# Expert weights read in the layout of the input, in place of a layout packed by slot

**Profile.** The page is one execution under the profiler, slowest core; times in us unless marked ns, Lnnn a source line. Parts: engine busy times, 40 slices in busy tenths (PEclk is TensorE's granted clock), DMA queues, the critical chain, the costliest instruction groups (busy, mean ns, idle before and its releaser), DMA issues.

```text
span 2543.6 us, 27613 instructions
## 1 busy us (share of the span) xinstructions
PE 2012.9 (79%) x11128; PEld 1264.0 (50%) x11128; DVE 872.5 (34%) x1659; ACT 707.4 (28%) x1229; POOL 265.3 (10%) x240
## 2 busy tenths in 40 slices
PE   5999998888977566665666666667879999998998
PEld 3766876667962111111111111116749974657984
DVE  3353476775661000000000000005646542555642
ACT  3243355566431000000000000004434431353531
POOL 2020144435011000000000000001010000120000
PEclk8999899999988887778777787878889998998998
DMA  7644043344656999999999999993415553304552
GB/s 273 208 145 141 27 118 98 92 132 125 198 197 272 428 428 428 429 429 429 428 428 428 429 428 429 428 414 111 140 34 166 191 198 125 133 17 141 183 182 103
DMA packets 186913, 618.99 MB, mean 243 GB/s; under 512 B 9008, under 2 KB 112816, under 8 KB 162240
## 3 DMA queue, kind: packets, MB, share of 16 engines
q1 hardware_dynamic: 174944, 597.93, 60.4%
q10 hardware_dynamic: 9520, 11.54, 1.6%
q0 software_dynamic: 2352, 8.19, 1.0%
HBM read 616.52 MB, written 1.11 MB: 243 GB/s over the span
## 4 chain that ended last, share of the span: by engine, by line
PE 53%; DMA 32%; DVE 8%; ACT 4%; issue 2%; SPq 0%; ACTq 0%; DVEq 0%
DMA ring<-in_w_eup 11%; DMA ring<-in_w_edown 11%; PE bank L484 10%; PE bank L486 10%; PE bank L485 10%; DMA ring<-in_w_egate 10%; PE bank L2020 4%; PE bank L2210 2%; PE bank L2037 2%; PE bank L1059 2%; DVE work L1629 2%; PE bank L573 2%; PE bank L544 2%; PE bank L1174 1%; ACT work L1478 1%
## 5 line engine op out<-in xcount | busy, mean ns | idle before, releaser
L2020 PE MATMUL bank<-ring,work 128*32 128x512 f32 x2048 | 317.4, 752 | 218.9 <-DMA ring<-in_w_eup 138.3
L466 POOL TENSOR_TENSOR ring_parts<-ring,ring_parts 128x512 fp32r<-128x512 f32 x153 | 205.0, 1373 | 1370.4 <-ACT ring_parts L449 1350.7
L2080 DVE TENSOR_TENSOR work<-bank,work 128x512 f32<-128x512 f32 x16 | 11.1, 692 | 892.2 <-PE bank L2020 892.2
L449 ACT CAST ring_parts<-ring 128x2048 fp32r<-128x2048 f32 (+2 forms) x137 | 252.8, 1848 | 177.3 <-DMA ring<-in_w_mlp_out 89.3
L2020 PEld LDWEIGHTS bank<-ring,work 128*32 128x32 f32 x2048 | 63.4, 124 | 463.3 <-issue 176.0
L2037 PE MATMUL bank<-ring,work 128*32 128x512 f32 x1024 | 185.3, 860 | 105.6 <-DMA ring<-in_w_edown 98.8
L455 DVE TENSOR_TENSOR ring_parts<-ring,ring_parts 128x2048 fp32r<-128x2048 f32 x94 | 214.9, 2290 | 146.1 <-ACT ring_parts L449 140.7
L484 PE MATMUL bank<-hT_hi,ring_parts 128*128 128x256 f32 (+1 forms) x576 | 200.1, 347 | 11.0 <-DVEq L296 5.5
L484 PE MATMUL bank<-hn_hi,ring_parts 128*128 128x256 f32 x640 | 186.5, 291 | 10.5 <-DVEq L296 10.5
L485 PE MATMUL bank<-hT_lo,ring_parts 128*128 128x256 f32 (+1 forms) x576 | 190.2, 330 | 0.0
L486 PE MATMUL bank<-hT_hi,ring_parts 128*128 128x256 f32 (+1 forms) x576 | 190.0, 330 | 0.0
(11 more groups left out here) (357 smaller groups left out, 3215.8 us busy)
## 6 DMA issues: line engine op xcount, KB each, us to landing
ring<-in_w_egate SPq DMA_DIRECT2D x64, 2048.0 KB, 16.1
ring<-in_w_eup SPq DMA_DIRECT2D x64, 2048.0 KB, 16.4
ring<-in_w_edown SPq DMA_DIRECT2D x64, 2048.0 KB, 16.6
ring<-in_w_in SPq DMA_DIRECT2D x36, 1024.0 KB, 6.7
ring<-in_w_mlp_in SPq DMA_DIRECT2D x32, 1024.0 KB, 5.3
ring<-in_w_mlp_out SPq DMA_DIRECT2D x32, 1024.0 KB, 5.0
ring<-in_w_ada SPq DMA_DIRECT2D x12, 2048.0 KB, 10.9
ring<-in_w_ab SPq DMA_DIRECT2D x12, 1024.0 KB, 5.1
```

Source lines behind the costliest of these rows:

```text
L449: act.copy(halves_of(name, ring_parts)[1], halves_of(name, ring)[0]).then_inc(hi_made, 1)
L466: ins = pool.tensor_tensor(lo[:, c:c + PIECE], whole[:, c:c + PIECE], hi[:, c:c + PIECE], ALU.subtract)
L2020: last = pe.matmul(bank[which][32 * n:32 * n + 32, :], xg[:, e2, 2 * c + k2, :], w[:, k2, 512 * n:512 * n + 512], start=c == 0 and k2 == 0 ...
```

**Old kernel.**

- median of 3 executions: 2544.36 us (2540.39 to 2545.38)
- the profiled execution: its time, its span: 2545.38 us, 2543.6 us
- PE (TensorE) busy: 2012.9 us, 79%
- VectorE, ScalarE, GpSimd busy: 872.5, 707.4, 265.3 us
- DMA queue of SyncE: packets, bytes: 174944, 597.93 MB
- loads of w_egate, w_eup, w_edown: 64 each, 2048 KB each, 16.1, 16.4, 16.6 us from issue to landing

**Computes.**

```python
D_MODEL, SEQ, N_EXPERTS, EXPERT_FF, EC_CAPACITY_FACTOR = 1024, 256, 16, 2048, 2
# w_exp_gate, w_exp_up: (1, 16, 1024, 2048); w_exp_down: (1, 16, 2048, 1024)

def _ec_moe(h, w_router, w_eg, w_eu, w_ed):
    Bsz, T, _ = h.shape
    cap = EC_CAPACITY_FACTOR * T // N_EXPERTS
    aff = jax.nn.softmax((h @ w_router).astype(jnp.float32), axis=-1)
    gate, idx = lax.top_k(jnp.transpose(aff, (0, 2, 1)), cap)
    b_idx = jnp.arange(Bsz)[:, None, None]
    xg = h[b_idx, idx]
    hid = jax.nn.silu(jnp.einsum('becd,edf->becf', xg, w_eg)) * jnp.einsum('becd,edf->becf', xg, w_eu)
    yo = jnp.einsum('becf,efd->becd', hid, w_ed) * gate[..., None].astype(h.dtype)
    return jnp.zeros_like(h).at[b_idx, idx].add(yo)
```

**Change tried.** The host no longer reorders the expert weights. A load now reads its 2 MiB out of the plain matrix: 256 rows of 2048 numbers for gate and up, 512 rows of 1024 numbers for down. The source pattern puts row t*128 + p into partition p at place t. The destination is the same bytes of the same slot, written as two or four pieces for each partition. Contents of the slots, the number of loads, their order and their waits are as before.

```diff
@@ layouts
-    for n, kt in (("gate", 2), ("up", 2), ("down", 4)):
-        w = a["w_exp_" + n][0]
-        out["w_e" + n] = w.reshape(NE, 4, kt, P, w.shape[2]).transpose(0, 1, 3, 2, 4).reshape(NE, 4, P, SLOT)
+    for n in ("gate", "up", "down"):
+        out["w_e" + n] = a["w_exp_" + n][0]
@@ expert_sources
-                for w in ("w_egate", "w_eup", "w_edown"):
+                for w, rows, n in (("w_egate", 2 * P, FF), ("w_eup", 2 * P, FF), ("w_edown", 4 * P, D)):
                     for c in range(4):
-                        yield d[w][bass.ds(e, 1), c].rearrange("e p n -> p (e n)")
+                        s = d[w][bass.ds(e, 1), rows * c:rows * c + rows, :].rearrange("e (t p) n -> p (e t) n", p=P)
+                        yield s, rows // P
@@ load_expert
-                for k, src in enumerate(expert_sources(e)):
+                for k, (src, kt) in enumerate(expert_sources(e)):
...
-                    sp.dma_start(ring[:, s, :], src).then_inc(slot_full[s], 16)
+                    sp.dma_start(ring[:, s, :].rearrange("p (t n) -> p t n", t=kt), src).then_inc(slot_full[s], 16)
```

**After the run.** The kernel now needs 0.91% more time.

| | before | after |
|---|---|---|
| median of 4 executions | 2544.87 us (2540.39 to 2547.17) | 2566.50 us (2564.83 to 2567.11) |
| span of the profiled execution | 2543.6 us | 2564.6 us |

The ratio is 1.0091, 95% interval 1.0079 to 1.0104: slower by 20 to 26 us.

The account below looks back on a forecast made before the run. Expert-weight transfers were taken to bound the experts' stage (402.7 MB at 428.5 GB/s, 940 us). Adding 9.4 us for gate and up and 14.1 us for down, together 23.5 us, to 2544.4 gave 2568 us; expected 2567 us, range 2552 to 2580.

Parts of the forecast that it names:

- The transfers set the pace of the experts' stage: Experts' stage: 192 loads of 2 MiB at 428.5 GB/s take 940 us, and any change in a load reaches the end.
- The cost of a short run can be read from another load of the same kernel: Expert loads: comparison with w_ada's 2 KiB runs at 387 to 389 GB/s gives 9.2 ns a run.
- The sum: Expert loads: 9.4 us for gate and up and 14.1 us for down, together 23.5 us added.
- The strongest other outcome: Expert loads: w_ada's lower rate is gone by 4 KiB, leaving 428.5 GB/s and 2544 us; no chance given.
- The other rival: Expert loads: neighbouring engines disturb one another, down to 388 GB/s for down loads alone, 33 us there; no chance given.
- TensorE's slack absorbs nothing: Experts' stage: TensorE is the one that waits, so its slack takes up none of the added 23.5 us.
- nothing behind the stage changes: After the experts' stage: no change in time, so the 23.5 us is added whole to 2544.4 us.

**Why the prediction was right.**

In short: the change made the kernel 21.6 us slower (2566.50 us against 2544.87, ratio 1.0091, interval 1.0079 to 1.0104) because each contiguous run of bytes costs a DMA engine about 9 ns beyond its bytes, the change cuts the same 402.7 MB into 40960 more runs, and the experts' stage has no slack for transfers. The forecast was 2567 us, slower (its sum of terms gives 2568).

1. *The transfers set the pace of the experts' stage, so what a load loses goes to the end.* Right. The rate over the middle of the stage fell from 428.5 to 418 GB/s at a full DMA share. For 402.7 MB that is 940 us against 963 us. The first matmul of the experts kept its place (782.8 and 783.3 us), the first on the last load of down moved by 23.8 us (1709.8 to 1733.6) and the end by 21.0 us.

2. *The cost of a short run can be read from another load of the same kernel.* Right. The loads of w_ada near the start, in runs of 2 KiB, moved 387 to 389 GB/s with the DMA engines as full as in the experts' stage, whose loads in runs of 16 KiB moved 428.5. Over 16 engines that is 84.5 and 612 ns a run, a line with 9.2 ns for each run and 36.8 ns per 1000 bytes. That line was tested where it had no points. At 4 KiB it gives 159.9 ns, 410 GB/s; with all expert weights cut so, 410 was measured. At 2 KiB in the experts' own loads it gives 388 GB/s; 387 was measured.

3. *The sum, 9.4 us for gate and up and 14.1 us for down, 23.5 us.* Right within the measurement. From the first load of up to TensorE's first matmul on the last load of down the kernel took 23.4 us more, and over the whole 21.6 us. With gate and up alone in the plain layout the kernel took 8.2 us more (ratio 1.0035, interval 1.0021 to 1.0049), with down alone 13.8 us more (1.0055, interval 1.0038 to 1.0072), and the two add up to the whole (22.0 beside 21.6 us). Down has half the bytes of the other two together and costs more, since its pieces are cut in four and not in two.

4. *The strongest other outcome, that the low rate at 2 KiB came from the short runs alone or from w_ada's wide row pitch (the distance between the rows that it reads) and is gone by 4 KiB.* It did not happen. With the packed order of addresses kept, and only gaps of 256 bytes that cut each 16 KiB into runs of 4 KiB, the kernel took 2590.0 us against 2545.83 (ratio 1.0167, interval 1.0150 to 1.0184). No other order of rows was in play there, so cutting into more runs is enough to slow it. The other rival, by which engines that read neighbouring rows disturb one another and the kernel loses more than forecast, isn't needed either. Down alone has both the runs and the plain order, and its 9.0 ns a run is no more than the 9.6 ns of the packed layout with runs of the same length (9.3 and 9.4 ns in the stretch where transfers set the pace). The record of one 4 KiB packet lasts 164 ns at the median in both traces. The gaps move the addresses too, and were not tried without the cuts; down alone has no gaps and the same cost.

5. *TensorE's slack absorbs nothing, and nothing behind the stage changes.* Right for the waits and for all that follows the last scatter. TensorE's waits for down weights grew from 91.9 to 111.2 us, and from the last scatter to the end the kernel took 825.1 us before and 825.2 us after. Between the last load and the last scatter about 3 us came back, which the forecast did not have: from the first matmul on that load to the start of the scatter's last one it took 8.7 us before and 5.8 us after. There the granted clock was 0.69 before and 1.00 after, and the scatter's eight matmuls took 5.57 and 3.70 us. They also took 3.70 us with gate and up alone, with down alone and with all loads in runs of 4 KiB, but 5.73 us with runs of 2 KiB. No run shows whether this gain comes with TensorE's thinner work or by chance. It is about as large as the gap between the sum (23.5 us) and the time (21.6 us).

The Trainium skill, "DMA: Bandwidth & Descriptors", section "Why small descriptors are slow (HBM only)", names a fixed overhead for each packet on a bus inside the engine and fixed bytes of metadata for each operation. The traces agree that there is a fixed cost, of about 9 ns a run. No run here shows which of the two it is, or whether it arises on the reading or on the writing side: source and destination were cut together in every run. The same page, section "Where 436 GB/s comes from", puts a ceiling of 435 GB/s on the ports. By the line through these traces a run of unlimited length would go at 16 / 0.0368 ns a byte, 435 GB/s, which agrees; the measured 428.5 at 16 KiB is 98.5% of it.

**What to carry to other kernels.**

Where transfers set the time and the DMA engines are full, count the contiguous runs and not only the bytes and the loads: here each run cost an engine about 9 ns, so 4 KiB instead of 16 KiB took 4.3% of the rate (428.5 to 410 GB/s), and 2 KiB took 9.7% (387), although every load was of 2 MiB. Laying weights out ahead so that a partition's share of a load is one run paid here, in a stage that waits for its transfers. Whether the same cost vanishes where the DMA engines have idle time was not tried. Two loads of the kernel with different runs, both in stretches with a full DMA share, were enough here to price a third before it was built.

When such a loss is small, a few us of TensorE's clock at the end of the stage can hide part of it. Here TensorE began on the last load 23.8 us later, and the kernel ended 21.0 us later.

**What the runs showed of the hardware beyond the forecast.**

The mean busy share of the DMA engines rose with the number of runs, 1.01 with 16 KiB, 1.03 with 4 KiB and 1.05 with 2 KiB, while the rate fell. A share over 1 means that the records of an engine's packets overlap. In the same stretch, from 1000 to 1600 us, the record of a packet lasts 614 ns at 16 KiB, 314 at 8, 164 at 4 and 88 at 2 KiB (medians of the traces), and these times fall on a line with about 14 ns for each packet, more than the 9 ns that a run costs in time. So neither the share nor the time of a single packet gives the cost of a run. It has to be taken from GB/s or from the time.

SyncE took longer to issue a load of several runs. Here are the down loads before and after (count, shortest, median and longest in ns):

```profile
L2686 SPq DMA_DIRECT2D ring<-in_w_edown x64: 327/333/333, 796.3 to 1693.6; - x64
```

```profile
L2686 SPq DMA_DIRECT2D ring<-in_w_edown x64: 368/373/373, 796.6 to 1715.1; - x64
```

Those 40 ns cost nothing visible: up to four loads are under way at a time, and one lands 17.0 us after its issue.

In the packed layout with gaps it grew further, here with four and with eight runs a partition:

```profile
L2688 SPq DMA_DIRECT2D ring<-in_w_edown x64: 539/543/544, 800.4 to 1738.4; - x64
```

```profile
L2688 SPq DMA_DIRECT2D ring<-in_w_edown x64: 1532/3732/5447, 800.0 to 1793.5; - x64
```

Why it grows so is not shown. The DMA engines stayed full with eight runs (1.05), so the issuing did not leave them idle.
